# Three modulation chunks moved from the queries' stage to the convolution's, one to the stage's front; stationaries by halves; all QKV low parts on VectorE

## The edit

Chunks 10 to 12 (layer 1, columns 6 to 8) are now built in the convolution's stage, with loads that GpSimd orders into one buffer (`ada_raw[:, 0]`), each half after VectorE has used up the one before. One chunk (now 21, column 9) stays in front of the queries' stage, and its two halves are loaded there with the first units. The later chunks are renumbered. The stationaries are built one channel tile at a time (eight instructions of half the size) in the other half of the area, and `conv_pe` counts tiles. VectorE makes all twelve low parts of the queries' stage. `cshift` and `crstd` move to another area.

```diff
-        dw_sel = ada_area("dw_sel", 0, [P, 2, TAP_GROUPS, 2 * STRIPS, CH])
+        dw_sel = ada_area("dw_sel", 8192, [P, 2, TAP_GROUPS, STRIPS, CH])
+        mid_acc = [hid_area("mid_acc0", 8192, [P, 512]), ada_acc, row_area("mid_acc2", 6144, [P, 512])]
...
-        ADA_QKV = [(18 + q, 1, 6 + q) for q in range(4)]
-        ADA_HEAD = ((2, 0, 8), (10, 0, 10), (22, 1, 10))
-        ADA_TAIL = ((9, 0, 9), (17, 0, 11), (23, 1, 11))
+        ADA_MID = [(10 + q, 1, 6 + q) for q in range(3)]
+        ADA_QKV = (21, 1, 9)
+        ADA_HEAD = ((2, 0, 8), (13, 0, 10), (22, 1, 10))
+        ADA_TAIL = ((9, 0, 9), (20, 0, 11), (23, 1, 11))
+        MID_FIRST, MID_PAST = ADA_MID[0][0], ADA_MID[0][0] + len(ADA_MID)
+        STEPS_BEFORE_MID = 8 + 8 * MID_FIRST
...
+        def mid_load(pool, q, h):
+            at = 2 * q + h
+            _, layer, c = ADA_MID[q]
+            pool.wait_ge(ada_step, STEPS_BEFORE_MID + 4 * at - (0 if at else 4))
+            src = rows3(ada_w_2[layer])[:, 4 * h:4 * h + 4, c * 512:c * 512 + 512]
+            pool.dma_start(ada_raw[:, 0], src).then_inc(mid_landed, 16)
+        def mid_unit(dve, q, h):
+            dve.wait_ge(mid_landed, 16 * (2 * q + h + 1))
+            ada_half(dve, ADA_MID[q][0], h, ada_raw[:, 0], mid_acc[q])
...                                             # SyncE, second MLP: its first chunk waits for chunk 12
+            if m == 1:
+                sp.wait_ge(ada_step, 8 + 8 * MID_PAST)
...                                             # SyncE, queries' stage
-                    if 2 <= c:
-                        ada_load(sp, ADA_QKV[c - 2], h)
+                    if c == 0:
+                        ada_load(sp, ADA_QKV, h)
...                                             # TensorE, a convolution
-                pe.wait_ge(sel_made, c + 1)
                 pe.wait_ge(*taps_in(c))
                 for kk in range(2):
+                    pe.wait_ge(sel_made, 2 * c + kk + 1)
                     for q in range(TAP_GROUPS):
                         for j in range(STRIPS):
                             last = mm(pe, ps[CH * j:CH * j + CH, 4 + c, kk * SEQ:(kk + 1) * SEQ],
-                                      dw_sel[:, c % 2, q, STRIPS * kk + j],
-                                      taps4[:, c % 3, kk, j, 4 * q:4 * q + SEQ], q == 0)
-                last.then_inc(conv_pe, 1)
+                                      dw_sel[:, kk, q, j], taps4[:, c % 3, kk, j, 4 * q:4 * q + SEQ], q == 0)
+                    last.then_inc(conv_pe, 1)
...                                             # TensorE, the convolution's stage
             conv_in(2)
+            pe.wait_ge(row_kept, 1)
+            ada_sum(pe, ADA_MID[0][0], mid_acc[0], 7)
             conv(0)
             conv_in(3)
...
             conv(1)
             pe.wait_ge(first_mean, 1)
+            ada_sum(pe, ADA_MID[1][0], mid_acc[1], 7)
             moments(0)
-            pe.wait_ge(row_kept, 1)
             conv(2)
             moments(1)
+            pe.wait_ge(ada_kept, MID_FIRST + 2 + 1)
             conv(3)
+            ada_sum(pe, ADA_MID[2][0], mid_acc[2], 0)
             moments(2)
...                                             # TensorE, queries' stage
-                ada_sum(pe, ADA_QKV[0][0])
-                pe.wait_ge(ada_kept, 18 + 2)
+                ada_sum(pe, ADA_QKV[0])
+                pe.wait_ge(ada_kept, ADA_QKV[0] + 2)
                 gate_row(pe, 1, 0)
...
-            qkv(2, lambda: ada_sum(pe, ADA_QKV[1][0]))
-            qkv(3, lambda: ada_sum(pe, ADA_QKV[2][0]))
-            qkv(4, lambda: ada_sum(pe, ADA_QKV[3][0]))
-            pe.wait_ge(ada_kept, 22 + 1)
+            qkv(2)
+            qkv(3)
+            qkv(4)
...                                             # VectorE, the convolution's stage
             for c in range(CHUNKS):
                 dve_step(dve, U_CIN + 2 * c)
                 glu(c)
                 dve_step(dve, U_CIN + 2 * c + 1)
+                mid_unit(dve, c // 2, c % 2)
+                if c == 2:
+                    ada_keep(dve, ADA_MID[0], 7)
             dve.wait_ge(first_mean, 1)
             for k in range(KT):
                 ...                            # the subtraction of the mean from tile k
+                if k == 1:
+                    ada_keep(dve, ADA_MID[1], 7)
+                if k in (1, 3):
+                    mid_unit(dve, 2, k // 2)
+            ada_keep(dve, ADA_MID[2], 0)
             dve.wait_ge(cs_sum, 1)
...                                             # VectorE, queries' stage
             for c in range(6):
-                if 1 <= c < 5:
-                    ada_keep(dve, ADA_QKV[c - 1])
-                dve_step(dve, U_QKV + 2 * c, turn=c > 0)
-                if c < 4:
-                    for h in range(2):
-                        ada_unit(dve, ADA_QKV[c][0], h)
+                if c == 1:
+                    ada_keep(dve, ADA_QKV)
+                for h in range(2):
+                    dve_step(dve, U_QKV + 2 * c + h)
+                    if c == 0:
+                        ada_unit(dve, ADA_QKV[0], h, skip(1))
...                                             # GpSimd
             pool.wait_ge(dw_ok, 1)
-            pool.wait_ge(ada_step, 8 + 8 * (ADA_TAIL[0][0] + 1))
+            mid_load(pool, 0, 0)
+            pool.wait_ge(ada_step, STEPS_BEFORE_MID)
-            for c in range(CHUNKS):
-                if c >= 2:
-                    pool.wait_ge(conv_pe, c - 1)
-                ...                            # dw_sel[:, c % 2], 128 x 2048
+            def stationaries(k):
+                if k >= 2:
+                    pool.wait_ge(conv_pe, k - 1)
+                ...                            # dw_sel[:, k % 2], 128 x 1024
+            stationaries(0)
+            stationaries(1)
+            mid_load(pool, 0, 1)
+            mid_load(pool, 1, 0)
+            stationaries(2)
+            stationaries(3)
+            mid_load(pool, 1, 1)
+            mid_load(pool, 2, 0)
+            stationaries(4)
+            stationaries(5)
+            mid_load(pool, 2, 1)
+            stationaries(6)
+            stationaries(7)
...
             mlp_pool(pool, 1)
-            for c in range(6):
-                pool_step(pool, U_QKV + 2 * c + 1)
```

More of the change, by code:

```diff
@@ L195, in build_kernel @@
         csg = row_area("csg", 4096, [P, 2, 2, SEQ])
-        cshift = acc_area("cshift", 0, [P, SEQ])
-        crstd = acc_area("crstd", 1024, [P, SEQ])
-        dw_sel = ada_area("dw_sel", 0, [P, 2, TAP_GROUPS, 2 * STRIPS, CH])
+        cshift = row_area("cshift", 4096, [P, SEQ])
+        crstd = row_area("crstd", 5120, [P, SEQ])
+        dw_sel = ada_area("dw_sel", 8192, [P, 2, TAP_GROUPS, STRIPS, CH])
+        mid_acc = [hid_area("mid_acc0", 8192, [P, 512]), ada_acc, row_area("mid_acc2", 6144, [P, 512])]
         Qs = big("Qs", 0, [P, TT, D])
@@ L233, in build_kernel @@
         ada_landed = [sem(f"ada_landed{i}") for i in range(2)]
+        mid_landed = sem("mid_landed")
         ada_step = sem("ada_step")
@@ L357, in split_lo @@
             nc.vector.tensor_tensor(lo[:, slot], raw[:, slot], hi[:, slot].bitcast(F32),
[L358 to L365, removed]
                                     ALU.subtract).then_inc(lo_made, 1)
@@ L726, in gate_row @@
         def gate_row(pe, layer, i):
-            pe.wait_ge(ada_kept, (10, 18, 18, 24)[2 * layer + i] + 1)
+            pe.wait_ge(ada_kept, (10, 21, 22, 24)[2 * layer + i] + 1)
             for k in range(KT):
@@ L832, in build_kernel, with skip @@
         ADA_IN = [(0, 0, 6), (1, 0, 7)]
-        ADA_QKV = [(18 + q, 1, 6 + q) for q in range(4)]
-        ADA_HEAD = ((2, 0, 8), (10, 0, 10), (22, 1, 10))
-        ADA_TAIL = ((9, 0, 9), (17, 0, 11), (23, 1, 11))
-        def ada_loop(m, i):
-            return [(2 * i + (8 * m + 3 + q), m, 2 * i + q) for q in range(2)]
+        ADA_MID = [(10 + q, 1, 6 + q) for q in range(3)]
[4 more added lines that the diff above has]
+        STEPS_BEFORE_MID = 8 + 8 * MID_FIRST
+        def ada_loop(m, i):
+            return [(2 * i + (11 * m + 3 + q), m, 2 * i + q) for q in range(2)]
+        def skip(m):
+            return len(ADA_MID) if m else 0
+        def mid_load(pool, q, h):
[4 more added lines that the diff above has]
+            pool.dma_start(ada_raw[:, 0], src).then_inc(mid_landed, 16)
         def ada_load(sp, chunk, h):
@@ L847, in ada_load, with ada_sum @@
             sp.dma_start(ada_raw[:, h], src).then_inc(ada_landed[h], 16)
-        def ada_sum(pe, number):
+        def ada_sum(pe, number, acc=None, bank=6):
+            acc = ada_acc if acc is None else acc
             pe.wait_ge(ada_step, number * 8 + 16)
@@ L853, in ada_sum, with ada_unit, ada_half, late_steps @@
             for q in range(4):
-                last = nc.tensor.matmul(ps[:, 6, q:q + 1], ada_acc[:, q * P:(q + 1) * P],
+                last = nc.tensor.matmul(ps[:, bank, q:q + 1], acc[:, q * P:(q + 1) * P],
                                         ones[:, 0:1], start=True, stop=True)
```

(55 more changed lines are left out.)

## The program it belongs to

```python
x = first_block(x, ...)                       # norm, mixing block, norm, MLP
cond = silu(c)                                # (1, 1024)
for i in range(2):
    mod = cond @ ada_w[i] + ada_b[i]          # 1024 x 6144 per layer: 12 chunks of 512 columns
    sh1, sc1, g1, sh2, sc2, g2 = split(mod, 6)
    h = rms_norm(x, mix_norm_g[i]) * (1 + sc1) + sh1
    if i == 0:                                # conformer convolution
        a, g = split(h @ conv_w_in + b_in, 2)
        u = a * sigmoid(g)
        u = causal_depthwise_conv(u, dw, width=31) + dw_b
        y = silu(layer_norm(u, ln_g, ln_b)) @ conv_w_out + b_out
    else:                                     # attention, 16 heads of 64
        q, k, v = split(h @ w_qkv, 3)
        y = attention(rms_norm(q), rms_norm(k), v) @ w_o
    x = x + g1 * y
    h = rms_norm(x, mlp_norm_g[i]) * (1 + sc2) + sh2
    x = x + g2 * (square(relu(h @ mlp_w1[i])) @ mlp_w2[i])
```

## The kernel as it stood

| what | value |
|---|---|
| time, median of 3 runs | 1107.28 us (1107.25 to 1114.85) |
| profiled execution: its own time | 1106.99 us |
| its span in the profile | 1105.2 us |
| mean granted TensorE clock | 0.987 of full speed |
| busy, share of the span | PE 95%, DVE 64%, ACT 45%, POOL 12% |
| 433 to 447 us (first convolution input) | PE 13.81 of 14.00 us, DVE 10.16 |
| 447 to 520 us (convolution) | PE 73.00 of 73.00 us, DVE 23.33, POOL 14.34, clock 1.00 |
| 520 to 548 us (normalisation, output projection) | PE 24.84 of 28.00 us, DVE 18.48 |
| 754 to 800 us (queries' stage, first half) | PE 41.79 of 46.00 us, DVE 39.62, POOL 9.63, clock 0.96 |
| 800 to 850 us (its second half) | PE 38.25 of 50.00 us, DVE 32.10, POOL 13.71, clock 0.90 |
| load of a modulation half, SyncE's queue (1 MB) | 7.3 us from issue to landing (median) |
| load of a broadcast row, GpSimd's queue (512 KB) | 4.6 to 5.8 us |
| split, low part, 128 x 2048 | 2.29 us on VectorE alone, 4.52 to 4.87 us on GpSimd |

### One profiled run, no edit

The page is one execution under the profiler, slowest core; times in us unless marked ns, Lnnn a source line. Parts: engine busy times, 40 slices in busy tenths (PEclk is TensorE's granted clock), DMA queues, the critical chain, the costliest instruction groups (busy, mean ns, idle before and its releaser), DMA issues.

```text
span 1105.2 us, 16813 instructions
## 1 busy us (share of the span) xinstructions
PE 1051.0 (95%) x6872; PEld 926.0 (84%) x6872; DVE 706.8 (64%) x823; ACT 492.0 (45%) x554; POOL 133.5 (12%) x74
## 2 busy tenths in 40 slices
PE   6999998999999999998999999998978799999998
PEld 6997776899999989976799999987856479989996
DVE  4868556687667687432696776668884748454463
ACT  5345546444344436332544433445324834444441
POOL 0030002010010040013011000001222501100000
PEclk9999999899999999999999999999989899999999
DMA  8884335729787753657258777863664324655540
GB/s 285 304 304 136 133 114 160 282 103 317 267 280 271 270 169 112 194 146 253 76 195 299 272 260 265 304 229 108 235 236 145 115 77 142 200 168 200 188 167 39
DMA packets 119740, 221.58 MB, mean 200 GB/s; under 512 B 6338, under 2 KB 20740, under 8 KB 119684
## 3 DMA queue, kind: packets, MB, share of 16 engines
q1 hardware_dynamic: 119056, 219.17, 58.4%
q0 software_dynamic: 432, 1.57, 0.4%
q10 hardware_dynamic: 196, 0.05, 0.0%
HBM read 215.07 MB, written 1.05 MB: 196 GB/s over the span
## 4 chain that ended last, share of the span: by engine, by line
PE 80%; DVE 10%; ACT 5%; issue 3%; DMA 1%; SPq 1%; ACTq 0%; DVEq 0%
PE ps L416 75%; DVE ada_acc L868 2%; ACT hi L346 2%; PE ps L854 2%; PE ps L453 1%; DVE lo L357 1%; PE ps L730 1%; PE ps L656 1%; DVE stat L1879 1%; DMA raw<-in_w_in 0%; DVE hTl L503 0%; DVE aS L1874 0%; ACT aS L1583 0%; ACT gate L1484 0%; DMA prow<-in_c 0%
## 5 line engine op out<-in xcount | busy, mean ns | idle before, releaser
L357 DVE TENSOR_TENSOR lo<-raw,hi 128x2048 fp32r<-128x2048 f32 x147 | 345.7, 2357 | 271.7 <-ACT hi L346 271.2
L346 ACT ACTIVATE hi<-raw 128x2048 fp32r<-128x2048 f32 x153 | 292.4, 1913 | 347.0 <-PE ps L416 333.2
L416 PE MATMUL ps<-hTh,hi 128*128 128x256 f32 x992 | 282.7, 285 | 2.0 <-DVE hTl L503 1.9
L416 PE MATMUL ps<-hTh,lo 128*128 128x256 f32 x992 | 280.7, 283 | 0.0
L416 PE MATMUL ps<-hTl,hi 128*128 128x256 f32 x992 | 280.6, 283 | 0.0
L416 PEld LDWEIGHTS ps<-hTh,hi 128*128 128x128 f32 x992 | 190.2, 192 | 3.8 <-DVE hTl L503 2.5
L416 PEld LDWEIGHTS ps<-hTl,hi 128*128 128x128 f32 x992 | 190.3, 192 | 0.3
L416 PEld LDWEIGHTS ps<-hTh,lo 128*128 128x128 f32 x992 | 190.3, 192 | 0.0
L416 PE MATMUL ps<-hi,hidh 128*128 128x512 f32 x416 | 162.7, 391 | 0.4 <-DVEq L651 0.4
L416 PE MATMUL ps<-hi,hidl 128*128 128x512 f32 x416 | 162.1, 390 | 0.0
L416 PE MATMUL ps<-lo,hidh 128*128 128x512 f32 x416 | 162.0, 389 | 0.0
(11 more groups left out here) (215 smaller groups left out, 905.9 us busy)
## 6 DMA issues: line engine op xcount, KB each, us to landing
raw<-in_mlp_w SPq DMA_DIRECT2D x64, 1024.0 KB, 5.3
ada_raw<-in_ada_w SPq DMA_DIRECT2D x48, 1024.0 KB, 7.3
raw<-in_w_in SPq DMA_DIRECT2D x21, 1024.0 KB, 7.4
raw<-in_w_ff_in SPq DMA_DIRECT2D x16, 1024.0 KB, 5.4
raw<-in_w_ff_out SPq DMA_DIRECT2D x16, 1024.0 KB, 6.5
raw<-in_attn_w_qkv SPq DMA_DIRECT2D x12, 1024.0 KB, 6.9
raw<-in_conv_w_in SPq DMA_DIRECT2D x8, 1024.0 KB, 5.8
taps<-u_pad SPq DMA_DIRECT2D x64, 71.0 KB, 2.5
```

What stands on the lines that cost most here:

```text
L346: nc.scalar.activation(hi[:, slot], raw[:, slot], ACT.Copy).then_inc(hi_made, 1)
L357: nc.vector.tensor_tensor(lo[:, slot], raw[:, slot], hi[:, slot].bitcast(F32), ALU.subtract).then_inc(lo_made, 1)
L416: return nc.tensor.matmul(o, lhs, rhs, start=start, stop=False, skip_group_check=True)
```

## Expected

TensorE was taken to bound both changed places, stalling on VectorE's modulation chunks in the queries' stage and never idle in the convolution. 1107.3 us less 15.5 saved plus 7.5 lost gave 1099 us, range 1093 to 1106.

## On the chip

Change in run time: -0.36%.

| | before | changed |
|---|---|---|
| time, median of 13 runs | 1107.27 us | 1103.8 us (1100.17 to 1105.19) |
| ratio | | 0.9964, 95% interval 0.9954 to 0.9974 |
| profiled execution: its own time, its span | 1106.99 us, 1105.2 us | 1104.98 us, 1103.2 us |
| mean granted clock of the profiled execution | 0.987 | 0.982 |
| busy share of the span | PE 95%, DVE 64%, ACT 45%, POOL 12% | PE 95%, DVE 64%, ACT 45%, POOL 10% |

The change is worth 0.36%, or 4 us by the ratio. The forecast was 1099 us, 8 us of gain. The profiled execution of the changed kernel is one of its slower ones: its executions spread over 5 us, the fastest at a mean clock of 0.989 to 0.990, the slowest at 0.982 to 0.984.

What follows compares the result with a forecast made beforehand.

Steps and rivals of the forecast that it cites:

- The queries' stage would gain 15 to 16 us: Queries' stage: 13.1 us of waits on modulation chunks should go, and another 2 to 3 us before the seven units.
- The broadcast: Queries' stage, before the seven units: the broadcast of 3.54 us, at half clock, may run in its 1.78.
- GpSimd's split and VectorE's multiply-add exclude each other: Queries' stage: a multiply-add of about 0.76 us twice took 4.97 us, one ending with a GpSimd split of 4.87.
- The last split ahead of the first softmax about cancels: Before the first softmax: the last split now stands ahead, but GpSimd's no longer stretches it; about no net effect.
- Three sums add about 3 us, and the third chunk's second half is ordered about 507 and lands near 516 us: Convolution: TensorE has no idle time, so three sums add about 3 us; the last half-chunk, ordered about 507, lands near 516.
- The last moments would end at 524 to 526 us instead of 518, 6 to 9 us lost, 7.5 in the sum: Convolution's end: the last chunk's late halves delay the layer norm's moments from 518 to about 524 to 526 us.
- its unlikely case, loads of 12 us or more: Convolution: GpSimd-ordered halves landing that late lose 17 us or more, half clock in gaps, about 1112 us; slower by over 1%: 0.08.
- GpSimd's late add: Convolution: GpSimd's adds, now later, can stretch VectorE's 3.2 us accumulation of the last chunk's second half.
- Net: Whole kernel: 1107.3 - 15.5 + 7.5 = 1099 us; within 1% 0.59, faster by over 1% 0.33.

## Looking back

### Why the time fell by 4 us and not by 8

The main cause: the third modulation chunk, moved into the convolution's stage, is loaded in two halves one after the other through one buffer, and the second half lands 10 us after it is ordered, when TensorE already needs what VectorE may only do behind it: the subtractions ahead of the last moments (the sums that the layer norm needs). TensorE waits 4.8 us at the end of the convolution and then runs partly at half clock. With these two loads left out and everything else in its place the kernel took 1095.9 us, ratio 0.9896; with the same loads, but the half accumulated behind the subtractions of the mean and summed behind the moments, 1095.3 us, ratio 0.9899; the changed kernel is at 0.9964. So 7 us of the 11 that the change could give were lost there.

Point by point:

- **The queries' stage would gain 15 to 16 us.** It gained 14.3 in the profiled pair (96.99 to 82.69 us). The mechanism came as told: the seven units that had taken 52.4 us take 38.8, and what stands ahead of them is 2.2 us shorter, together 15.8 us. The broadcast took 2.97 us and not 3.54, not the 1.78 (half of that) that full clock might have given. The last two units gave 1.5 us back to a stretch at half clock. In five other kernels with the same code in this stage it took 81.0 to 84.2 us, a gain of 12.8 to 16.0 us. By elimination the credit goes to the chunks that left: with all low parts on VectorE but the four chunks still there, the kernel took 1107.8 us, ratio 1.0012, although no multiply-add was stretched any more. The chunks gone with GpSimd's splits kept was not measured.
- **GpSimd's split and VectorE's multiply-add exclude each other.** It holds. A step of 0.76 us took 4.97 us beside a GpSimd split of 4.87. When the removal of two loads let GpSimd's stationaries slip beside an accumulation, its four steps took 6.35 us instead of 3.11. The Trainium skill, SBUF — State Buffer, section Who interferes with whom, says that a VectorE instruction with two SBUF inputs contends with a GpSimd instruction that reads SBUF, for a pair of ports that is an exclusive lock. The traces agree: the multiply-add that began 0.46 us into the split ended 0.56 us after it.
- **The last split ahead of the first softmax about cancels.** From the end of the last QKV unit to the end of the first row maxima it was 6.5 us before and after.
- **Three sums add about 3 us, and the third chunk's second half is ordered about 507 and lands near 516 us.** It was ordered at 505.5 and landed at 516.0. That the clock reading fits is in part luck: the stage had begun 1.7 us earlier than the one the forecast was reckoned on, so the half came 1.7 us later within it. Two sums and small waits made 2.9 us by the end of the last convolution; with the third sum, about 1 us at full clock, it is nearly 4.
- **The last moments would end at 524 to 526 us instead of 518, 6 to 9 us lost, 7.5 in the sum.** This is the step that failed. They ended at 528.8, in a stage that had begun 1.7 us earlier, so 12.4 us were lost there and 14.2 with the output projection. That the half would land late and hold TensorE up was foreseen; what follows the landing was summed at full clock. The gap of 4.8 us brought half clock with it: third sum 1.87 instead of about 1.0 us, moments 6.8 instead of 3.8 us, output projection 1.8 us longer. The forecast had kept the half clock for its unlikely case, loads of 12 us or more; a load of 10.4 us was enough, as the half clock follows TensorE's gap and not the load as such: with the same wait filled by idle-bank matmuls the sum and the moments ran at full rate. The four accumulation steps also took 4.25 us instead of 3.1, the first of them beside GpSimd's late add, which the forecast had named. From the 6 us at the range's lower end to the 12.4 measured it is, to within 0.3 us, 3.9 us of half clock, 1.1 of stretched accumulation and 1.7 of landing later within the stage.
- **How much of that is clock** depends on the execution. In the profiled one it is at most 5.7 us (0.9 for the sum, 3.0 for the moments and 1.8 for the projection). The projection's part is less certain: it took 23.1 us before and 24.9 changed, but anywhere from 23.1 to 24.1 in six other profiled kernels without this gap and its half clock, so up to 0.9 us of the 1.8 can come without them. With 20 idle-bank matmuls that fill the gap, the stage is 5.3 us shorter in the profiled execution, but the median is 1101.5 us, ratio 0.9945 (0.9928 to 0.9962) against 0.9964 (0.9954 to 0.9974), only 2 us better. The changed kernel's executions go from 1100.2 us at a mean clock of 0.989 to 1105.2 us at 0.984, so it looks as if the gap does not always cost the same; only one of these executions has a trace.
- **Net.** 15.5 us of gain against 7.5 of loss was forecast, 1099 us, and the measured 1103.8 us lies in the range of 1093 to 1106. In the profiled execution the second term was 14.2 us. In the median it was some 10 us, an estimate: a gain of 14.3 us less the 4 us measured. Either way the mis-sized term is the loss in the convolution. That the median stayed inside the range was not reckoned: in the profiled pair the two stages cancel.

What stays open: why this load took 10.4 us where the one before took 6.4. In that stretch the second MLP's first four megabytes were loading on the other queue: with what it shared, 361 GB/s moved from 500 to 515 us. The trace points there, as no packet of this load moved for its first 4.1 us while the other queue moved 390 GB/s, where the load before had its first packet after about 1.5 us. But no run took the MLP's loads away, and two earlier loads of the same kind took 10.3 and 9.9 us although their first packets, too, moved after about 1.5 us. Whether the order of GpSimd's adds mattered was not tried either.

### What to carry to other kernels

Work that moves into an idle engine brings its data's latency along. When a buffer is refilled only after it is used up, the chain is load, use, load, use, and its last use must stand behind what the busy engine needs next, not ahead of it: the same loads and work, placed behind, were worth 7 us here. Reckon a gap of the busy engine twice, once as idle time and once as the half clock that may follow it. And when one item is taken out of an in-order queue for a test, ask what was waiting behind it: keep the wait and drop only the transfer.

### What the runs showed of the hardware

- One modulation half of 1 MB, ordered by GpSimd, took from 5.7 to 10.4 us to land (8.2 us median of six, the five in the convolution's stage 6.4 to 10.4); on SyncE's queue the median was 7.3 us.
- A load that GpSimd had ordered moved no packet for 4.1 us while the other queue moved 390 GB/s.
- TensorE was at half clock after a gap of 4.8 us, and after one of 3.5 us: 1.91 to 2.05 us for four moments' matmuls that take 1.03 to 1.13 us at full clock. With 4.7 us of filler matmuls in the gap the granted clock was 1.00 from 515 to 530 us.
- The exclusion is not only for multiply-adds. With the loads left out and the order kept, a product of one tensor with a column of factors, 0.49 us in the changed kernel, was stretched to 2.06 us beside GpSimd's stationary, which ran from 497.4 to 499.5 us:

```profile
497.75 2.06 DVE L885 TENSOR_SCALAR mid_acc<-ada_raw,cond 128x512 f32<-128x512 f32 x1
```
